# Position bias of a sparse attention: read in row order from a skewed memory copy and added by VectorE, instead of added by a product with an exchange matrix

## Chip, cores and metric
One core of a Trainium2 chip runs the whole program. The metric is the device time of one execution in microseconds. The kernel before takes 4268.71 us, the median of three runs (4267.6 to 4273.99).

## What is computed
Three transformer-like blocks run one after the other on 256 positions of width 2048, in float32. The change is in the attention of the second block: 16 heads, 4 key/value heads, 256 queries and 256 keys. A small "index" network scores every key for every query, and only the 64 best keys of a query stay in the softmax. A bias that depends on the distance between query and key, and on the head, is added to the scores:

```python
_, idx = lax.top_k(score, top_k)                      # top_k = 64
logits = einsum('bqgrd,bqngd->bqgrn', qg, k_sel) * (HEAD_DIM ** -0.5)
bucket = rel_bucket(q_pos[None, :, None] - idx)       # 32 buckets of the distance
bias = rel_bias[bucket]                               # (32, 16 heads)
logits = where(valid, logits + bias, -1e30)
p = softmax(logits, axis=-1)
```

The kernel keeps all 256 keys and adds a mask of 0 or -1e30 in place of the gather.

## The kernel before, in words
Nearly all of the work is products of activations with weights that are streamed from memory once. A weight matrix is cut into units of 256 columns (2 MB); a unit is loaded in two halves of 1 MB into a ring of four slots, so two units fit. `prefetch` on SyncE (SP) issues the load of a half as soon as `quarters_done` says that the slot's old content is used up (L155). A unit is worked off in four quarters. For each, ScalarE (ACT) rounds the weights to float32r in one of two buffers `w_hi` (`round_weights`, L193, 128x1024), VectorE (DVE) makes the remainder `ring_r` (`rest_of_weights`, L199), and TensorE (PE) does 16 products with `w_hi` and 8 with the remainder (L250 or L253). ACT copies each finished unit out of PSUM (L406). ACT rounds two quarters ahead of PE: while PE works on quarters 2 and 3 of a unit, ACT rounds quarters 0 and 1 of the next one. Other work is written between the quarters of such a `side` product, so that it runs beside the weights.

Every engine runs its own instructions strictly in order and waits on semaphores; the order is that of the Python code. Stages are `nc.Block()`s; the next begins on all engines when all have ended the last.

**The index stage** (`sparse_attention`, from L2106). PE makes the bias as a function of distance, `bvec`, 16 heads x 512 distances (L2120), ACT copies it to 16 partitions of the arena (L2140), SP writes it to the DRAM tensor `bias_scratch` (L2110), waits for that write, and reads it back twice, 8 heads each, as 128 partitions x 8 heads x 384 values (L2114): partition p gets the row shifted by p. Only after this SP comes to `side.sp`, the loads of the third and later units of `sgu_u`, the side product of this stage; its first two units lie in the ring from the stage before. PE meanwhile does 16 index products of 64x256 (L2131): four, unit 0, six, unit 1, the last six, and then units 2 to 7. ACT passes each index product through a Relu (L2145), and after its work for units 0 and 1 (which ends with rounding quarters 0 and 1 of the following unit) goes on with the next Relus. DVE sums the Relus with weights (L2164, L2166), then does the top-k in eight rounds (L2176, L2179) with its part of the units between them.

**The attention stage** (`attention`, L913). The bank of head h in PSUM is filled by `qk(h, ps)`; the transposed probabilities have one bank, the output another. PE's order for head h is: scores of head h+1 (L2192, L2194), one quarter of the side product `sgu_v`, the four transposes of head h (L954, after DVE's `p_done`), one more quarter, the two products with V (L963, after ACT's copy of the transposes). DVE's order: reciprocal and scaling of head h (L1002, L1004), copy of the output of head h-1 (L996), `maximum(h + 1)` (L982 adds the mask to the scores from PSUM, L984 reduces), then two quarters of L199. ACT's order: exponentials of head h+1 (L1026), L193 for a quarter, the copy of the transposes of head h (L1045), L193 for another quarter; in every second head, the copy of the finished unit (L406) goes ahead of that last L193. Since the rows that come back from `bias_scratch` run in reverse order over the partitions, `qk` adds the bias by a product with the 128x128 exchange matrix (L2194), accumulated in PSUM on top of Q K (L2192).

## Time and profile before

| | |
|---|---|
| median of three runs | 4268.71 us |
| the profiled execution, its own time | 4270.07 us |
| its span, first to last instruction | 4268.3 us |
| PE matmul busy | 3945.4 us, 92% |
| PE weight load busy | 3849.3 us, 90% |
| DVE busy | 2482.2 us, 58% |
| ACT busy | 1752.6 us, 41% |
| DMA, mean over the span | 150 GB/s |
| mean granted clock of TensorE | 0.963 of full speed |

Times in the rows are in us from the start of the span; the profiled execution is 1.77 us longer than its span. The index stage runs from 1693 to 1800 us, the attention stage from 1800 to 1945 us; both are a small part of the whole, so what the change does is read in those two stretches and not in the shares of the span. A float32 product of 256 columns shows as two MATMUL records.

### The profile page before, as it was taken

What the parts mean: (1) busy time and instruction counts of PE and PEld (TensorE: products, weight loads), DVE (VectorE), ACT (ScalarE), POOL (GpSimd) and SP (SyncE); (2) the same over time, 40 slices, a digit from 0 to 9 for tenths busy, and PEclk for the clock granted to TensorE, in tenths of its full rate; (3) what the DMA queues carried; (4) which work ended last, traced back from release to release, by engine and by line L of the source; (5) the groups of instructions that cost most, each with busy time, mean ns of one, the idle gap of its engine ahead of it and who ended that gap; (6) DMA issues with size and microseconds to landing.
All of it is one profiled execution on the core that took longest, in us unless ns stands there. A gap on an engine that the chain in (4) does not pass through costs nothing. (4 is left out here: it accounts for less than half of the span.)

```text
span 4268.3 us, 87471 instructions
## 1 busy us (share of the span) xinstructions
PE 3945.4 (92%) x36378; PEld 3849.3 (90%) x36378; DVE 2482.2 (58%) x3458; ACT 1752.6 (41%) x2224; POOL 0.2 (0%) x4
## 2 busy tenths in 40 slices
PE   7999999889898998996898999999898899988998
PEld 7999999889898898996898999999898788888898
DVE  4789764875545653556555545455645655565454
ACT  3434443435444443444344444343344333344543
POOL 0000000000000000000000000000000000000000
PEclk9999999899999998998999999999999999999999
DMA  4545444235444545433354555555554311134453
GB/s 173 177 164 185 159 150 168 99 115 173 146 168 140 193 167 171 159 125 140 131 195 158 180 184 181 183 183 182 177 171 155 110 42 42 42 110 130 148 169 138
DMA packets 99246, 638.54 MB, mean 150 GB/s; under 512 B 11136, under 2 KB 14592, under 8 KB 28224
## 3 DMA queue, kind: packets, MB, share of 16 engines
q1 hardware_dynamic: 98976, 634.65, 43.0%
q8 instruction: 205, 3.36, 0.3%
q14 instruction: 65, 0.53, 0.0%
HBM read 626.18 MB, written 8.42 MB: 149 GB/s over the span
## 5 line engine op out<-in xcount | busy, mean ns | idle before, releaser
L253 PE MATMUL ps_gemm<-arena_r,w_hi 128*128 128x256 f32 x16576 | 2223.2, 287 | 133.9 <-ACT w_hi L193 56.4
L253 PEld LDWEIGHTS ps_gemm<-arena_r,w_hi 128*128 128x128 f32 x16576 | 2105.7, 195 | 155.3 <-issue 89.9
L199 DVE TENSOR_TENSOR ring_r<-ring,w_hi 128x1024 fp32r<-128x1024 f32 (+3 forms) x1264 | 1417.0, 1126 | 1172.1 <-ACT w_hi L193 1160.0
L193 ACT ACTIVATE w_hi<-ring 128x1024 fp32r<-128x1024 f32 (+3 forms) x1264 | 1228.9, 978 | 1277.8 <-PE ps_gemm L253 1039.3
L253 PE MATMUL ps_gemm<-arena_r,ring_r 128*128 128x256 f32 x8288 | 1199.5, 286 | 47.6 <-DVE ring_r L199 46.9
L253 PEld LDWEIGHTS ps_gemm<-arena_r,ring_r 128*128 128x128 f32 x8288 | 1088.5, 194 | 57.8 <-DVE ring_r L199 55.4
L250 PE MATMUL ps_gemm<-w_hi,arena_r 128*128 128x256 f32 (+1 forms) x1408 | 192.4, 288 | 1.0 <-ACT w_hi L193 0.9
L1092 DVE SCALAR_TENSOR_TENSOR arena<-arena,vecs (+15 forms) x480 | 192.9, 470 | 0.0
L250 PEld LDWEIGHTS ps_gemm<-w_hi,arena_r 128*128 128x128 f32 x1408 | 179.6, 195 | 2.8 <-ACT w_hi L193 1.8
L406 ACT ACTIVATE arena<-ps_gemm 128x512 f32 (+2 forms) x99 | 59.1, 597 | 244.1 <-PE ps_gemm L253 190.7
L427 ACT ACTIVATE act_tmp<-ps_gemm 128x512 f32<-128x512 f32 x70 | 41.7, 596 | 158.1 <-PE ps_gemm L253 158.1
L1681 ACT ACTIVATE arena<-ps_gemm 128x512 f32<-128x512 f32 (+2 forms) x72 | 39.4, 547 | 158.0 <-PE ps_gemm L1609 100.5
L250 PE MATMUL ps_gemm<-ring_r,arena_r 128*128 128x256 f32 (+1 forms) x704 | 102.2, 284 | 0.0
L1609 PE MATMUL ps_gemm<-arena 64*64 64x64 f32 x2176 | 80.8, 222 | 15.0 <-DVE arena L1722 9.8
L250 PEld LDWEIGHTS ps_gemm<-ring_r,arena_r 128*128 128x128 f32 x704 | 93.1, 195 | 0.3 <-DVE ring_r L199 0.3
L1609 PEld LDWEIGHTS ps_gemm<-arena 64*64 64x64 f32 x2176 | 71.2, 136 | 23.5 <-issue 17.0
L1609 PE MATMUL ps_aux<-arena 64*64 64x64 f32 x2176 | 79.4, 221 | 3.7 <-DVE dve_tmp L1775 1.9
L447 DVE TENSOR_TENSOR arena<-ps_gemm,arena 128x512 f32 x48 | 33.2, 692 | 80.5 <-PE ps_gemm L253 80.5
L1609 PEld LDWEIGHTS ps_aux<-arena 64*64 64x64 f32 x2176 | 71.7, 137 | 6.0 <-DVE dve_tmp L1775 2.0
L470 DVE TENSOR_TENSOR arena<-act_tmp 128x512 f32 x32 | 22.1, 692 | 75.3 <-ACT act_tmp L427 75.3
L378 ACT ACTIVATE arena_r<-arena (+1 forms) x66 | 41.7, 632 | 40.7 <-DVE arena L461 25.0
L1681 ACT ACTIVATE arena<-ps_aux 128x512 f32<-128x512 f32 (+2 forms) x72 | 37.9, 526 | 49.9 <-PE ps_aux L1609 39.4
(319 smaller groups left out, 2267.7 us busy)
## 6 DMA issues: line engine op xcount, KB each, us to landing
ring<-in_ff SPq DMA_DIRECT2D x128, 1024.0 KB, 5.2
ring<-in_w_out SPq DMA_DIRECT2D x48, 1024.0 KB, 5.2
ring<-in_gate SPq DMA_DIRECT2D x32, 1024.0 KB, 4.9
ring<-in_conv_a SPq DMA_DIRECT2D x16, 1024.0 KB, 5.0
ring<-in_conv_b SPq DMA_DIRECT2D x16, 1024.0 KB, 4.9
ring<-in_gla_v SPq DMA_DIRECT2D x16, 1024.0 KB, 5.0
ring<-in_conv_z SPq DMA_DIRECT2D x16, 1024.0 KB, 5.0
ring<-in_conv_out SPq DMA_DIRECT2D x16, 1024.0 KB, 4.9
```

The source lines that it names most:

```text
L193: nc.scalar.activation(w_hi[q % 2][:, 0:size], ring[slot][:, part], ACT.Copy).then_inc(hi_ready, 1)
L199: nc.vector.tensor_tensor(ring_lo[slot][:, part], ring[slot][:, part], w_hi[q % 2][:, 0:size].bitcast(F32), ALU.subtract).then_inc(lo_read ...
L250: mm = nc.tensor.matmul(bank[:, 0:cols], r[:, kk, c * P:(c + 1) * P], w[:, k * cols:(k + 1) * cols], start=start, stop=stop)
L253: mm = nc.tensor.matmul(bank[0:cw, 0:T], w[:, k * cols + c * cw:k * cols + (c + 1) * cw], r[:, kk, :], start=start, stop=stop)
L378: nc.scalar.activation(s.chunks(s.split[0], i2, j), s.chunks(s.dst, i2, j), ACT.Copy).then_inc(split_hi, 1)
L406: nc.scalar.activation(d, ps, ACT.Copy, scale=s.scale).then_inc(bank_free, 1)
L427: a = nc.scalar.activation(tmp[slot][:, :, :], ps, f)
L447: nc.vector.tensor_tensor(d, ps, d, ALU.add).then_inc(bank_free, 1)
L470: last = nc.vector.tensor_tensor(d, t, t, ALU.mult)
L1092: x = nc.vector.scalar_tensor_tensor(out=ch(CV, cc, lag, T), in0=ch(U, cc, 0, T - lag), scalar=w, in1=ch(CV, cc, lag, T), op0=ALU.mult, op ...
L1609: x = mm(out[R, c * CH:(c + 1) * CH], lhs[R, c, :], rhs[R, c, :], start=True, stop=True)
L1681: cp = lambda o, i: nc.scalar.activation(o, i, ACT.Copy)
```

## The change
The write to DRAM now takes every head's row of 512 values 128 times: copy p starts at element p * (16 * 512 + 1) of a scratch of 129 rows. SP reads row p of that scratch at a fixed offset of 127, so partition p gets its row shifted the other way, in the order of the queries. No exchange matrix is needed: it is no longer loaded, its products leave `qk`, and `maximum` adds the bias on DVE in two additions from PSUM (one per half of the queries), waits for them, and adds the mask in a third operation from SBUF to SBUF.

```diff
@@ attention, maximum(h)
-                            link(nc.vector.tensor_tensor(pbuf[:, h % 2, :, :], ps, mask, ALU.add))
+                            for t in range(TT):
+                                x = nc.vector.tensor_tensor(pbuf[:, h % 2, t, :], ps[:, t, :], bias(h, t), ALU.add)
+                            link(x)
+                            link(nc.vector.tensor_tensor(pbuf[:, h % 2, :, :], pbuf[:, h % 2, :, :], mask, ALU.add))
@@ sparse_attention
-            exch = sb("exchange", [P, P])
-                     loads=(("bucket_onehot", onehot), ("rel_bias", rel[:, :]), ("exchange", exch[:, :]),
+                     loads=(("bucket_onehot", onehot), ("rel_bias", rel[:, :]),
-            scratch = nc.dram_tensor("bias_scratch", (NH, 512), F32, kind="Internal").ap()
+            ROW = NH * 512
+            scratch = nc.dram_tensor("bias_scratch", (P + 1, ROW), F32, kind="Internal").ap()
@@ sync, index stage
                     sp.wait_ge(act_b, 1)
-                    sp.dma_start(scratch, bvec).then_inc(dma_b, 16)
+                    skewed = bass.AP(tensor=scratch.tensor, offset=scratch.offset, ap=[[512, NH], [ROW + 1, P], [1, 512]])
+                    sp.dma_start(skewed, bvec.rearrange("h (a z) -> h a z", a=1).broadcast_to([NH, P, 512])).then_inc(dma_b, 16)
                     sp.wait_ge(dma_b, 16)
                     for k in range(2):
-                        src = bass.AP(tensor=scratch.tensor, offset=scratch.offset + 8 * k * 512, ap=[[1, P], [512, 8], [1, 384]])
+                        src = bass.AP(tensor=scratch.tensor, offset=scratch.offset + 8 * k * 512 + P - 1, ap=[[ROW, P], [512, 8], [1, 384]])
                         sp.dma_start(RBv[k], src).then_inc(dma_b, 16)
                     side.sp(sp)
@@ qk
-                    nc.tensor.matmul(ps[:, t * T:(t + 1) * T], Q[:, h, t * P:(t + 1) * P], KI[:, h // (NH // NKV), :], start=True, stop=False)
-                    off = P * (1 - t)
-                    mm = nc.tensor.matmul(ps[:, t * T:(t + 1) * T], exch[:, :], RBv[h // 8][:, h % 8, off:off + T], start=False, stop=True)
+                    mm = nc.tensor.matmul(ps[:, t * T:(t + 1) * T], Q[:, h, t * P:(t + 1) * P], KI[:, h // (NH // NKV), :], start=True, stop=True)
                 return mm
+
+            def bias(h, t):
+                off = P * (1 - t)
+                return RBv[h // 8][:, h % 8, off:off + T]
```

SP's queue in the index stage, before and with the change (the sizes are partitions x copies x elements; "waits" names the semaphore):

```order
246 L2110 DMA bias_scratch<-arena 16x512 [waits s11_bias_copied]
247 L2114 DMA arena<-bias_scratch 128x8x384 [waits s11_bias_moved]
248 L2114 DMA arena<-bias_scratch 128x8x384
249 L168 UNCONDITIONAL_BRANCH
250 L168 ISA
251 L155 ISA [waits quarters_done]
252 L155 DMA ring<-in_sgu_u 128x2048
```

```order
245 L2114 DMA bias_scratch<-arena 16x128x512 [waits s11_bias_copied]
246 L2118 DMA arena<-bias_scratch 128x8x384 [waits s11_bias_moved]
247 L2118 DMA arena<-bias_scratch 128x8x384
248 L168 UNCONDITIONAL_BRANCH
249 L168 ISA
250 L155 ISA [waits quarters_done]
251 L155 DMA ring<-in_sgu_u 128x2048
```

The order is the same; the write is 128 times as large, and both reads and the first load of `sgu_u` stand behind the wait for it.

VectorE in the attention stage, from `maximum` of head 1 to that of head 2 (`ps_aux` holds the scores, `arena` the probabilities, the bias and the mask, `ring_r` the remainder of the weights):

```order
1082 L982 TENSOR_TENSOR arena<-ps_aux,arena 128x512
1083 L984 TENSOR_REDUCE small<-arena 128x2
1084 L199 TENSOR_TENSOR ring_r<-ring,w_hi 128x1024 x2
1085 L1002 RECIPROCAL small<-small 128x2
1086 L1004 TENSOR_SCALAR arena<-arena,small 128x256 x2
1087 L996 COPY arena<-ps_aux 128x256
1088 L982 TENSOR_TENSOR arena<-ps_aux,arena 128x512
```

```order
1083 L983 TENSOR_TENSOR arena<-ps_aux,arena 128x256 x2
1084 L985 TENSOR_TENSOR arena<-arena 128x512
1085 L987 TENSOR_REDUCE small<-arena 128x2
1086 L199 TENSOR_TENSOR ring_r<-ring,w_hi 128x1024 x2
1087 L1005 RECIPROCAL small<-small 128x2
1088 L1007 TENSOR_SCALAR arena<-arena,small 128x256 x2
1089 L999 COPY arena<-ps_aux 128x256
1090 L983 TENSOR_TENSOR arena<-ps_aux,arena 128x256 x2
```

`maximum` was one addition and the reduction; it is now two additions of 256 columns, one of 512, and the reduction. The rest of VectorE's order stands as it was. On TensorE the L2194 products leave each head's scores and nothing else moves.

## Rows read from the trace of the kernel before

**Rows 1.** Page, part 1: busy us, share of the span, instructions.
```profile
PE 3945.4 (92%) x36378; PEld 3849.3 (90%) x36378; DVE 2482.2 (58%) x3458; ACT 1752.6 (41%) x2224; POOL 0.2 (0%) x4
```

**Rows 2.** Timeline of SP's queue: start us, us, engine, line, operation, out<-in, count.
```profile
1695.60 0.32 SPq L2110 DMA_DIRECT2D bias_scratch<-arena  x1
1697.18 1.00 SPq L2114 DMA_DIRECT2D arena<-bias_scratch  x2
1703.66 70.98 SPq L155 DMA_DIRECT2D ring<-in_sgu_u  x12
```

**Rows 3.** Stretches, write of the bias: us, busy (x), clock, DMA share, GB/s.
```profile
1696.40:1696.50 0.10, 0.10 (x4) 0.00 (x0) 0.00 (x0) 0.10 (x2) 0.00 (x0) 0.50 0.75 143
1696.50:1696.60 0.10, 0.10 (x4) 0.00 (x0) 0.00 (x0) 0.10 (x2) 0.00 (x0) 0.50 0.38 82
1696.60:1696.70 0.10, 0.10 (x2) 0.00 (x0) 0.08 (x1) 0.10 (x1) 0.00 (x0) 0.50 0.21 62
1696.70:1696.80 0.10, 0.10 (x2) 0.00 (x0) 0.10 (x1) 0.10 (x1) 0.00 (x0) 0.50 0.13 41
```

**Rows 4.** Stretches, reading the bias back, with one half of a unit.
```profile
1698.10:1709.50 11.40, 11.40 (x97) 11.24 (x97) 4.21 (x5) 3.41 (x4) 0.00 (x0) 1.00 1.01 366
1698.50:1706.00 7.50, 7.50 (x65) 7.50 (x64) 2.69 (x3) 2.64 (x3) 0.00 (x0) 1.00 1.06 374
```

**Rows 5.** Timeline, index stage, from unit 1 to unit 2 of `sgu_u` (last bracket: idle before).
```profile
1720.06 1.06 ACT L193 ACTIVATE w_hi<-ring 128x1024 fp32r<-128x1024 f32 x1 [1.82 <-PE ps_gemm L253]
...
1723.85 0.60 ACT L406 ACTIVATE arena<-ps_gemm 128x512 f32<-128x512 f32 x1 [2.73 <-PE ps_gemm L253]
...
1724.34 1.05 ACT L193 ACTIVATE w_hi<-ring 128x1024 fp32r<-128x1024 f32 x1
...
1725.71 0.97 PE L2131 MATMUL ps_aux<-arena 64*128 64x256 f32 x4 [0.84 <-ACT arena L2145]
...
1726.61 2.17 PE L253 MATMUL ps_gemm<-arena_r,w_hi 128*128 128x256 f32 x16
...
1735.44 1.22 PE L253 MATMUL ps_gemm<-arena_r,ring_r 128*128 128x256 f32 x8 [0.90 <-DVE ring_r L199]
```

**Rows 6.** Stretches, granted clock (the number before the DMA share) after an idle time.
```profile
1693.00:1698.00 5.00, 4.90 (x15) 2.51 (x16) 1.35 (x4) 1.97 (x5) 0.00 (x0) 0.50 0.03 7
1698.00:1703.00 5.00, 5.00 (x43) 5.00 (x43) 1.86 (x3) 1.19 (x3) 0.00 (x0) 0.98 0.97 340
```

**Rows 7.** Timeline, attention: TensorE's weight loads in the scores of a head.
```profile
1821.14 0.41 PEld L2192 LDWEIGHTS ps_aux<-arena 128*128 128x128 f32 x2
...
1821.57 0.41 PEld L2194 LDWEIGHTS ps_aux<-arena,exchange 128*128 128x128 f32 x2
...
1822.01 0.41 PEld L2192 LDWEIGHTS ps_aux<-arena 128*128 128x128 f32 x2
...
1829.92 0.41 PEld L2192 LDWEIGHTS ps_aux<-arena 128*128 128x128 f32 x2
```

**Rows 8.** Timeline, attention: the chain beside it, in two heads.
```profile
1820.69 0.60 ACT L406 ACTIVATE arena<-ps_gemm 128x512 f32<-128x512 f32 x1 [2.21 <-PE ps_gemm L250]
...
1824.46 0.68 DVE L982 TENSOR_TENSOR arena<-ps_aux,arena 128x512 f32<-128x512 f32 x1
...
1827.85 0.58 ACT L1045 ACTIVATE arena<-ps_aux 128x512 f32<-128x512 f32 x1
...
1829.15 0.74 PEld L963 LDWEIGHTS ps_aux<-arena 128*128 128x128 f32 x4
...
1835.45 0.58 ACT L1045 ACTIVATE arena<-ps_aux 128x512 f32<-128x512 f32 x1
...
1837.92 0.74 PEld L963 LDWEIGHTS ps_aux<-arena 128*128 128x128 f32 x4
```

**Rows 9.** Timeline, index stage: VectorE operations nearest to the new ones.
```profile
1730.74 0.76 DVE L2176 MAX8 small<-arena 128x8 f32<-128x256 f32 x2
...
1778.07 0.69 DVE L2185 TENSOR_TENSOR arena<-arena,causal 128x512 f32<-128x512 f32 x1
```

More of the change, by code:

```diff
@@ L910, in _, with attention @@
                         x.then_inc(normed, 1)
-        def attention(nh, qk, v, o, pbuf, ptbuf, mask=None, side=None, gate=None, split=None):
+        def attention(nh, qk, v, o, pbuf, ptbuf, mask=None, bias=None, side=None, gate=None, split=None):
             (qk_done, mx_done, exp_done, p_done, chain, tr_done, trc_done, o_done, oc_done) = stage_sems(
@@ L2191, in qk @@
                 for t in range(TT):
-                    nc.tensor.matmul(ps[:, t * T:(t + 1) * T], Q[:, h, t * P:(t + 1) * P], KI[:, h // (NH // NKV), :], start=True, stop=False)
-                    off = P * (1 - t)
-                    mm = nc.tensor.matmul(ps[:, t * T:(t + 1) * T], exch[:, :], RBv[h // 8][:, h % 8, off:off + T], start=False, stop=True)
-                return mm
+                    mm = nc.tensor.matmul(ps[:, t * T:(t + 1) * T], Q[:, h, t * P:(t + 1) * P], KI[:, h // (NH // NKV), :], start=True, stop=True)
+                return mm
+            def bias(h, t):
+                off = P * (1 - t)
+                return RBv[h // 8][:, h % 8, off:off + T]
             PB = S[8][:, 0:4, :].rearrange("p (b t) s -> p b t s", b=2)
             PT = S[8][:, 4:8, :].rearrange("p (b t) s -> p b t s", b=2)
-            attention(NH, qk, lambda h, s: VN[:, s, (h // (NH // NKV)) * P:(h // (NH // NKV) + 1) * P], lambda h: Q[:, h, :], PB, PT, mask=MK,
+            attention(NH, qk, lambda h, s: VN[:, s, (h // (NH // NKV)) * P:(h // (NH // NKV) + 1) * P], lambda h: Q[:, h, :], PB, PT, mask=MK, bias=bias,
                       side=G("sgu_v", H, "copy", natural=True, dst=flat(S[7], 0, DC).rearrange("p (t n) -> p t n", t=TT)))
@@ L2409, in layout @@
     a["level_masks"] = m
-    a["exchange"] = (s + t == P - 1).astype(np.float32)
     a["causal_t"] = (s <= t).astype(np.float32)
```

## The prediction

> **What bounds the kernel now.** The page first: TensorE's matmuls are busy 92% of the span and its weight loads 90%, VectorE 58%, ScalarE 41% [rows 1]. So what takes time from TensorE's queue can count in full, and what goes to VectorE costs only where TensorE comes to wait for it. The change touches two stages out of 4268 us, so I read those stages in the timeline and leave the shares alone. In the index stage the reader is to see what SP does one after the other: write of the bias, 1.58 us later the two reads, then the loads of `sgu_u` [rows 2]. In the attention stage TensorE has no gap: every head's scores begin 8.78 us after those of the head before (1821.14 and 1829.92) [rows 7], while ScalarE and VectorE run a chain beside it that ends shortly before TensorE needs it [rows 8].
>
> **The write of the bias.** It grows from 16 x 512 to 16 x 128 x 512 values of 4 bytes, 4.19 MB, still out of 16 partitions. The rate is not known; two kinds of rows bound it. The same 16 partitions moved their 32 KB in four tenths of a microsecond, at 143, 82, 62 and 41 GB/s, mean 82 [rows 3]. The reads of the bias, rows of 1.5 KB into 128 partitions, ran at 374 GB/s [rows 4]. The lower end is nearer: same source, same size of piece. But its mean holds a start and a tail, which a long transfer hardly has, so I take the middle of its mean and its peak, 112 GB/s: 4.19 MB in 37.4 us. The bounds are 51.1 us (82 GB/s) and 11.2 us (374 GB/s), with 29.3 us (143 GB/s) between them.
>
> The Trainium skill has two rules here that speak against each other. "SBUF — State Buffer", section Door 1, says that partitions 0 to 15 reach 4 of 16 ports and measured 104 GB/s; by its figure the estimate would be 40 us and the sum 3 us higher, and the four rows agree with it so far as 32 KB can. "DMA: Bandwidth & Descriptors", in the section on why a semaphore rises by 16, lets a transfer whose slowest dimension is 16 run on all 16 engines, which by itself points at full rate; that is the first rival.
>
> **What stands behind it.** SP waits for the write, then issues the reads and only then the first load of `sgu_u`. In the trace the write is issued at 1695.60, its data starts at 1696.40 and ends at 1696.80, and the reads are issued at 1697.18 [rows 2, 3]: 0.8 + 0.4 = 1.2 us beside the data. With the change the reads are issued at 1695.60 + 1.2 + 37.4 = 1734.2. From their issue to the end of the traffic of both reads and one 1 MB half of a unit took 12.3 us (1697.18 to 1709.50) [rows 2, 4]. The same bundle, with 0.6 us to land (from the 0.4 us above, a little more for its size), puts the first half of unit 2 at 1747.1.
>
> Who waits for it: ScalarE rounds quarter 0 of unit 2 at 1720.06 [rows 5], so its instruction now stands 27 us. Queued behind it on ScalarE are the copy of unit 1, the rounding of quarter 1 and the Relus of the last six index products. TensorE can make four of these products and then stands at the fifth, as unit 2 is written behind them; VectorE's top-k waits too. Before, the copy of unit 1 came at 1723.85, only after TensorE's unit 1, and the rounding of quarter 1 at 1724.34 [rows 5]. Now they follow at once: 1747.1 + 1.06 + 0.5 = 1748.7, 24.3 us later. From there the chain is as before (last index products 1725.71, unit 2 at 1726.61), so **TensorE begins unit 2 24.3 us late**. In general the delay is the time of the data less 13.1 us, and nothing below that. After it the loads run ahead again; every later step of the stage moves with it.
>
> The clock: after TensorE had stood for 11.9 us, its granted clock was 0.50 over the 5 us from 1693 (1.2 GHz of the two levels 1.2 and 2.4), with the engine busy 4.90 us, and 0.98 in the next 5 us [rows 6]. A restart after 25 us should cost as much: half of 5 us, 2.5. But in the third quarter of unit 2 TensorE waits 0.90 us for VectorE's top-k anyway [rows 5]. Net +1.6 us.
>
> **The attention, TensorE's side.** An exchange product holds the weight loads for 0.43 us (1821.57 to 1822.01, the next load of L2192) [rows 7]. Two in each of 16 heads go: 32 x 0.43 = 13.8 us, 0.86 per head. In head 0 and 1 at the lower clock they cost more, but that stretch at half speed then falls on the product behind them, so I count no more.
>
> **The attention, VectorE's side.** Its new addition of 512 columns from SBUF to SBUF costs what the old one from PSUM did: 0.69 in L2185 against 0.68 in L982 [rows 8, 9]. New are two additions of 256 columns from PSUM and one more wait on VectorE's own semaphore. No row has just these. Below: two MAX8 of 256 columns, one behind the other, 0.76 [rows 9]; above, two additions each as long as the one of 512, 1.37 [rows 8]. I take the first, as the count of columns is the same, and 0.04 for the wait: +0.80 us per head, 12.8 in all, none of it on TensorE.
>
> Where the cover ends: the chain runs through `maximum`, the exponentials, a rounding and the copy of the transposes (L1045), for which TensorE's V product (L963) waits. In a head that ends a weight unit the copy of the unit goes ahead of the chain; L1045 ends at 1828.43 and L963 begins at 1829.15, 0.72 us of slack. In the other head it is 1837.92 - 1836.03 = 1.89 us [rows 8]. The chain grows by 0.80 and TensorE's path from one to the other shrinks by 0.86, together 1.66. The first kind falls short by 0.94 us, the second still has 0.23. Eight heads of the first kind: 7.5 us of new idle time on TensorE, given back from the 13.8. **The attention gains 6.3 us.** Bounds: 13.8 if VectorE's additions are hidden, 0 or a loss of a few us if a pair costs 1.37 (0.61 more per head, 9.8 in all, so -3.5).
>
> The load of the exchange matrix that goes (64 KB, issued among other constants) had nobody waiting; zero, and if its cover is gone, zero too, since it is removed. ScalarE issues what it did.
>
> **Sum.** +24.3 + 1.6 - 6.3 = +19.6 us. Against the profiled execution, 4270.07 + 19.6 = 4289.7; that one stands 1.4 us above the median of the runs, so for the median I say 4268.7 + 19.6 = **4288.3 us**.
>
> **Rivals.**
> - *The write runs at full rate.* The 16 partitions are no limit, 16 engines take a row each, and the 4.19 MB go at 374 GB/s. For it: the reads do this with pieces of 1.5 KB [rows 4], and the four rows of the write are a first microsecond. Against it: at its peak the write had 143 GB/s and a DMA share of 0.75, so its pieces were on the engines and slow [rows 3]. Data 11.2 us, less than 13.1, so no delay and no restart; the attention's 6.3 stays: 4262.4 us, not slower. It decides from 17.8 us on (236 GB/s), where 4.7 us of delay and 1.6 of clock eat the gain. Chance 0.10.
> - *VectorE takes the whole gain.* The write is as forecast, but a pair of additions costs 1.2 us or more, or the chain binds in all heads: +25.9, 4294.6 us, to 4298.1 at the bound of -3.5. For it: VectorE's chain has 0.72 us in every second head. Against: the MAX8 pair. Chance 0.15.
> - *The write is as slow as its short row or slower*, 82 GB/s: delay 38.0, 4268.7 + 38.0 + 1.6 - 6.3 = 4302.0 us. For it: that is the mean measured. Against: the tail in it. Chance 0.10.
> - *The write at its short row's peak*, 143 GB/s: delay 16.2, 4280.2 us; with all of the 13.8 kept, 4272.7. Chance 0.07.
> - The forecast, 95 to 130 GB/s with the attention gaining 3 to 9 us, 4281 to 4298 us, has the remaining 0.58.
>
> **Numbers.** A measurement of this kernel can tell about 0.2%, 8.5 us, from no change. Slower by more: the forecast, the second and third rival, and most of the fourth, 0.87. Within 0.2%: the first rival nearly whole, a little of the fourth, 0.10. Faster: only full rate and the whole 13.8 together (4254.9), 0.03. The range 4276 to 4305 leaves out the first rival, the lower end of the fourth and the slowest tail of the third.
>
> **What the profile after would show.** The reads issued 38 us behind the write (10 to 12 if the first rival holds); DMA near 110 GB/s in between; TensorE idle from about 1725 to 1750, released by a Relu, behind ScalarE's rounding, which waits for a load of `sgu_u`; clock 0.5 for some 5 us after it. In the attention, no L2194, heads 8 to 9 us apart in alternation (7.9 and 8.9), mean about 8.4, with L963 waiting for L1045 in every second. I am wrong if the write lands within 18 us, if TensorE does not stand in the index stage, or if the attention stage does not shorten.

## The result and the profile after

The changed kernel takes 4296.34 us in the median of 5 runs (4288.51 to 4300.65), the kernel before 4268.39 us in 5 runs on the same chip. The ratio is 1.0063, with a 95% interval of 1.0048 to 1.0077: 28 us slower. The forecast was 4288.3 us, in a range of 4276 to 4305; sign and range hold, the point is 8 us low. The profiled execution took 4299.61 us, its span is 4297.8 us.

The page, part 1, of the changed kernel, and its line on memory:

```profile
PE 3939.4 (92%) x36314; PEld 3843.0 (89%) x36314; DVE 2493.7 (58%) x3490; ACT 1752.1 (41%) x2224; POOL 0.2 (0%) x4
HBM read 626.12 MB, written 12.58 MB: 149 GB/s over the span
```

TensorE has 6.0 us less work than in [rows 1] and the kernel is longer all the same: the time is in idle stretches, and the shares don't show where. SP's queue in the index stage does (start us, us, engine, line, operation, out<-in, count):

```profile
1694.59 0.33 SPq L2114 DMA_DIRECT2D bias_scratch<-arena  x1
1737.62 1.00 SPq L2118 DMA_DIRECT2D arena<-bias_scratch  x2
```

From the issue of the write to that of the reads it is 43.03 us, where [rows 2] had 1.58. What the write moved meanwhile, and what the engines did, is in the stretches of 10 us (length; busy time of TensorE, its weight loads, VectorE, ScalarE, GpSimd; granted clock; DMA share; GB/s):

```profile
1700.00:1710.00 10.00, 9.18 (x76) 8.60 (x74) 3.65 (x4) 3.97 (x6) 0.00 (x0) 1.00 0.93 103
1710.00:1720.00 10.00, 9.98 (x79) 9.65 (x80) 6.09 (x9) 3.79 (x7) 0.00 (x0) 1.00 0.93 104
1720.00:1730.00 10.00, 3.74 (x31) 3.16 (x29) 0.00 (x0) 0.00 (x0) 0.00 (x0) 0.88 0.92 101
1730.00:1740.00 10.00, 0.00 (x0) 0.00 (x0) 0.00 (x0) 0.00 (x0) 0.00 (x0) 0.50 0.68 86
1740.00:1750.00 10.00, 0.00 (x0) 0.00 (x0) 0.00 (x0) 0.00 (x0) 0.00 (x0) 0.50 1.06 393
1750.00:1760.00 10.00, 6.03 (x31) 5.38 (x32) 6.93 (x13) 5.60 (x10) 0.00 (x0) 0.58 0.78 324
```

The write holds 92 to 93% of the DMA engines' time and moves 101 to 104 GB/s; the reads and the weights behind it move 393 GB/s at a share of 1.06. All three engines stand for more than 20 us. The same place in the timeline of the instructions (the last bracket is the idle time before, and its releaser); it answers to [rows 5]:

```profile
1722.61 1.13 PE L2135 MATMUL ps_aux<-arena 64*128 64x256 f32 x8
1751.15 1.06 ACT L193 ACTIVATE w_hi<-ring 128x1024 fp32r<-128x1024 f32 x1 [34.05 <-DMA ring<-in_sgu_u]
1752.12 0.58 ACT L406 ACTIVATE arena<-ps_gemm 128x512 f32<-128x512 f32 x1
1752.60 1.05 ACT L193 ACTIVATE w_hi<-ring 128x1024 fp32r<-128x1024 f32 x1
1753.97 1.49 PE L2135 MATMUL ps_aux<-arena 64*128 64x256 f32 x4 [30.22 <-ACT arena L2149]
1755.39 3.50 PE L253 MATMUL ps_gemm<-arena_r,w_hi 128*128 128x256 f32 x16
```

ScalarE's rounding waits for a load of `sgu_u`; TensorE makes its index products and then stands 30.22 us on a Relu of ScalarE's that is queued behind the rounding. Unit 2 begins at 1755.39. Its first 16 matmuls take 3.50 us, in [rows 5] 2.17.

The attention, of TensorE the V products of four heads (L963), then VectorE's `maximum` of one, which answers to [rows 8]:

```profile
1847.52 1.07 PE L963 MATMUL ps_aux<-arena 128*128 128x256 f32 x4
1856.30 1.13 PE L963 MATMUL ps_aux<-arena 128*128 128x256 f32 x4 [0.68 <-ACT arena L1048]
1864.31 1.06 PE L963 MATMUL ps_aux<-arena 128*128 128x256 f32 x4
1873.08 1.13 PE L963 MATMUL ps_aux<-arena 128*128 128x256 f32 x4 [0.68 <-ACT arena L1048]
```

```profile
1842.65 0.75 DVE L983 TENSOR_TENSOR arena<-ps_aux,arena 128x256 f32<-128x256 f32 x2
1843.43 0.69 DVE L985 TENSOR_TENSOR arena<-arena 128x512 f32<-128x512 f32 x1
```

Heads are 8.78 and 8.01 us apart in turn, where [rows 7] have 8.78 each. Every second V product waits 0.68 us for ScalarE's copy of the transposes (L1048 here, L1045 before). The stretch of the whole stage, from the first scores to the first load of the next stage, before and after in this order:

```profile
1800.33:1945.19 144.86, 142.29 (x1024) 136.45 (x1024) 76.99 (x128) 62.57 (x121) 0.00 (x0) 0.99 0.34 118
```

```profile
1829.28:1967.74 138.46, 130.63 (x960) 125.03 (x960) 88.45 (x160) 61.76 (x121) 0.00 (x0) 0.99 0.35 123
```

TensorE's busy time falls by 11.66 us, its idle time rises from 2.57 to 7.83, and the stage is 6.40 us shorter.

From the same timelines of SP comes a ledger. Times between marks, in us; the marks are the write's issue, the first scores of the attention, the first load of the gating stage (`in_sgu_g`), the residual's next load, `head_ones`, the spill of the RWKV gate and its reload, and the first output. Both kernels ran a second time for their profile alone (e10, e11, below), and the two profiles of each agree.

| stretch | before | again | change | again | difference of the first two profiles |
|---|---|---|---|---|---|
| index stage | 104.7 | 104.7 | 134.7 | 134.7 | +30.0 |
| attention | 144.9 | 144.9 | 138.5 | 138.7 | -6.4 |
| gating | 250.4 | 250.4 | 250.5 | 249.8 | +0.1 |
| to `head_ones` | 855.5 | 855.5 | 859.0 | 859.1 | +3.5 |
| to the spill | 304.5 | 304.5 | 304.6 | 304.5 | 0 |
| RWKV scan | 409.0 | 409.1 | 412.4 | 412.5 | +3.4 |
| to the output | 492.1 | 492.0 | 492.1 | 492.1 | 0 |

The sum is +30.6 us against the write's issue, which itself came 1.0 us earlier in the profiled execution: 29.6, where the two profiled times differ by 4299.61 - 4270.07 = 29.5. (That 1.0 us is scatter: in the second profiles the write was issued at 1694.19 before and at 1695.10 with the change.) The forecast had the first two lines and not the 6.9 us of the rest. The first two repeat to 0.3 us. The rest need not be as large in other executions: the two profiled executions of the change, 4299.61 and 4299.81 us, are near the top of its five, 4288.51 to 4300.65, and the medians of both kernels differ by 28.0.

### The profile page after: what moved, and what is told of

The parts are those of the page before. It is cut to its first block and busy times, and to the rows that moved or that the text cites. A ratio compares the mean times of both kernels' runs of the same rounds, so it can differ in the third digit from the quotient of the medians.

```text
span 4297.8 us, 87374 instructions
## 1 busy us (share of the span) xinstructions
PE 3939.4 (92%) x36314; PEld 3843.0 (89%) x36314; DVE 2493.7 (58%) x3490; ACT 1752.1 (41%) x2224; POOL 0.2 (0%) x4
## 5 line engine op out<-in xcount | busy, mean ns | idle before, releaser
L470 DVE TENSOR_TENSOR arena<-act_tmp 128x512 f32 x32 | 22.2, 692 | 75.3 <-ACT act_tmp L427 75.3
```

Source lines behind the costliest of these rows:

```text
L470: last = nc.vector.tensor_tensor(d, t, t, ALU.mult)
```

## The experiments

**1. The other way to read a skewed bias, with the small write.** The attention is as in the change: no exchange products, three additions on VectorE. The write is again 16 x 512, in mirrored order, and VectorE reads its rows backwards. The diff is against the changed kernel.

```diff
-            ROW = NH * 512
-            scratch = nc.dram_tensor("bias_scratch", (P + 1, ROW), F32, kind="Internal").ap()
+            scratch = nc.dram_tensor("bias_scratch", (NH, 512), F32, kind="Internal").ap()
...
-                    skewed = bass.AP(tensor=scratch.tensor, offset=scratch.offset, ap=[[512, NH], [ROW + 1, P], [1, 512]])
-                    sp.dma_start(skewed, bvec.rearrange("h (a z) -> h a z", a=1).broadcast_to([NH, P, 512])).then_inc(dma_b, 16)
+                    sp.dma_start(scratch, bvec).then_inc(dma_b, 16)
...
-                        src = bass.AP(tensor=scratch.tensor, offset=scratch.offset + 8 * k * 512 + P - 1, ap=[[ROW, P], [512, 8], [1, 384]])
+                        src = bass.AP(tensor=scratch.tensor, offset=scratch.offset + 8 * k * 512 + 1, ap=[[1, P], [512, 8], [1, 384]])
...
-                return RBv[h // 8][:, h % 8, off:off + T]
+                x = RBv[h // 8][:, h % 8, P * t:P * t + T]
+                return bass.AP(tensor=x.tensor, offset=x.offset + T - 1, ap=[list(x.ap[0]), [-1, T]])
...
-    a["bucket_onehot"] = (np.arange(32)[:, None] == bucket[None, :]).astype(np.float32)
+    a["bucket_onehot"] = (np.arange(32)[:, None] == bucket[None, ::-1]).astype(np.float32)
```

> The attention change alone. The bias still comes in row order and VectorE adds it as in the changed kernel, but the write stays 32 KB: the distances are mirrored in the one-hot table, the reads have step 1 per partition as before, and VectorE reads its bias operand with step -1. My theory: the whole loss is the 4.19 MB write and the loads that stand behind it, and the attention stage gains 6.4 us. So the index stage is as before (reads issued 1.6 us after the write, no idle time of TensorE from 1725 to 1755), the attention stage 138.5 us instead of 144.9, and the time 4262 us. Rival (VectorE's additions cost something elsewhere too, or the backward operand is slow): 4268 us or more, and an addition over 0.5 us.

Measured: 4268.51 us (11 runs), before 4268.99 (25 runs), ratio 1.0002, interval 0.9993 to 1.0011. The index stage took 104.7 us as before and the attention 139.0, so the gating stage began 5.9 us sooner behind the write's issue. TensorE's waits in the attention (engine, tile, line, releaser: us in all, times, longest):

```profile
PE ps_aux L963 <- ACT arena L1048: 5.7, 8, 1.0
```

The pair of additions takes no longer for the backward step. By lines and forms (busy us, mean ns, idle before):

```profile
L983 DVE TENSOR_TENSOR arena<-ps_aux,arena 128x256 f32<-128x256 f32 x32 | 11.9, 415 | 2.2 <-PE ps_aux L2194 2.2
L985 DVE TENSOR_TENSOR arena<-arena 128x512 f32<-128x512 f32 x16 | 11.1, 692 | 0.5
```

So without the large write the 28 us are gone, and the attention's gain is there where it arises. It is not there at the end: from the first load of the gating stage to the output this profile has 2324.4 us and the one of before 2311.6. That is 12.8 us more in stages that the edit does not touch. How much of it is typical this profile can't say: its execution took 4275.85 us, 7.3 above the median of its 11 runs. By the medians, 0.5 us faster in all with 5.9 gained by then, 5.4 of the 5.9 us are eaten. Experiments 10 and 11 take that up.

**2. The kernel before with the large write beside it.** The write goes to a tensor that nobody reads, and SP waits for it. The diff is against the kernel before.

```diff
+                    big = nc.dram_tensor("bias_big", (P + 1, NH * 512), F32, kind="Internal").ap()
+                    skewed = bass.AP(tensor=big.tensor, offset=big.offset, ap=[[512, NH], [NH * 512 + 1, P], [1, 512]])
                     sp.dma_start(scratch, bvec).then_inc(dma_b, 16)
-                    sp.wait_ge(dma_b, 16)
+                    sp.dma_start(skewed, bvec.rearrange("h (a z) -> h a z", a=1).broadcast_to([NH, P, 512])).then_inc(dma_b, 16)
+                    sp.wait_ge(dma_b, 32)
...
```

> The write alone. The kernel before, with the 4.19 MB skewed write added behind its small one (into a tensor that nobody reads), and SP waiting for both; the exchange product stays. My theory: the index stage loses 29 to 31 us as in the changed kernel, the attention stage stays at 144.9 us, the time is that of the changed kernel plus 6.4, 4298 to 4304 us. Rival (the reads from a scratch spread over 4 MB are what is slow, or the loss is in the attention): below 4290 us.

Measured: 4302.98 us (4 runs), ratio 1.0078, interval 1.0063 to 1.0093, so +34 us. SP's queue:

```profile
1694.96 0.42 SPq L2113 DMA_DIRECT2D bias_big<-arena  x1
1738.12 1.01 SPq L2117 DMA_DIRECT2D arena<-bias_scratch  x2
```

43.16 us from issue to reads, and TensorE's first scores at 1829.39 where the change has 1829.28. So the write and its wait cost the whole loss and more. The change lies 6.6 us below this kernel, and its attention gives 6.4. From the gating stage's first load to the output this profile has 2316.0 us, 4.4 more than before, though VectorE's work and the attention's length (144.9 us) are those of before: a loss in later stages doesn't need the new additions.

**3. The source rows spread over the partitions.** The 16 rows of the bias lie on partitions 0, 8, ... 120 (the table is repeated eight times, the product has 128 rows) and not on 0 to 15. Bytes, pieces and destinations are the same. The diff is against the changed kernel.

```diff
-                    sp.dma_start(skewed, bvec.rearrange("h (a z) -> h a z", a=1).broadcast_to([NH, P, 512])).then_inc(dma_b, 16)
+                    sp.dma_start(skewed, bvec[0:P:8, :].rearrange("h (a z) -> h a z", a=1).broadcast_to([NH, P, 512])).then_inc(dma_b, 16)
...
-                    nc.tensor.matmul(psa[0:NH, 3, :], rel[:, :], onehot, start=True, stop=True).then_inc(pe_b, 1)
+                    nc.tensor.matmul(psa[:, 3, :], rel[:, :], onehot, start=True, stop=True).then_inc(pe_b, 1)
...
```

> The same write, 16 rows copied 128 times each with the same skewed destination, but the 16 source rows lie on partitions 0, 8, ..., 120 instead of 0 to 15 (the bias table is loaded with every head eight times, so the product gives every row on eight partitions). My theory: the rate is set by how many SBUF ports the source partitions reach; these reach twice as many, so the write takes 20 to 22 us at about 205 GB/s, the delay is 8 to 9 us instead of 30, and the time about 4275 us. Rival (the destination is what is slow: rows at 4-byte offsets in DRAM, or the 2 KB pieces): still 43 us at 100 GB/s and 4296 us.

Measured: 4278.24 us (10 runs), ratio 1.0021, interval 1.0012 to 1.0030. SP's queue, and a stretch in the write:

```profile
1694.58 0.66 SPq L2114 DMA_DIRECT2D bias_scratch<-arena  x1
1717.84 1.02 SPq L2118 DMA_DIRECT2D arena<-bias_scratch  x2
```

```profile
1700.00:1705.00 5.00, 5.00 (x44) 5.00 (x43) 2.04 (x2) 1.84 (x2) 0.00 (x0) 1.00 0.96 198
```

23.26 us in place of 43.03, 198 GB/s in place of 103, at nearly the same DMA share (0.96 and 0.93). The engines were on their pieces all the time in both; it is the partitions that the pieces come from that set their speed. 18 us of the 28 go. The rest is more than was expected: TensorE's unit 2 begins 42.35 us behind the write's issue, 11.3 later than before, where 8 to 9 were expected.

**4. The loads ahead of the wait.** SP issues the loads of units 2 and 3 right behind the write, and only then waits for it. The diff is against the changed kernel.

```diff
+                    for g in (side.g0 + 2, side.g0 + 3):
+                        for half in range(2):
+                            sp.wait_ge(quarters_done, 4 * g + 2 * half - 6)
+                            load_half(sp, g, half)
                     sp.wait_ge(dma_b, 16)
...
-                    side.sp(sp)
+                    prefetch(sp, side.g0 + 2, side.n - 2)
```

> The changed kernel, but SP issues the loads of units 2 and 3 of the side product before it waits for the write; the wait, the reads and the other loads follow. Theory A (a load takes its turn behind the write's pieces in the DMA engines' queues): the loads land only when the write ends, about 1738 to 1742, so only the two reads no longer stand ahead; TensorE's unit 2 starts 9 to 12 us earlier than in the changed kernel, 4285 us. Theory B (only SP's wait is what delays them, and the engines have room for the loads beside a write at 100 GB/s): they land within 10 us or so of their issue, no idle time in the index stage, 4262 to 4265 us.

Measured: 4286.67 us (8 runs), ratio 1.0036, interval 1.0026 to 1.0047. The loads are issued, and ScalarE waits none the less (SP's queue; ScalarE's timeline; a stretch):

```profile
1701.27 20.65 SPq L155 DMA_DIRECT2D ring<-in_sgu_u  x4
1736.89 5.97 SPq L2122 DMA_DIRECT2D arena<-bias_scratch  x2
```

```profile
1739.40 1.06 ACT L193 ACTIVATE w_hi<-ring 128x1024 fp32r<-128x1024 f32 x1 [23.42 <-DMA ring<-in_sgu_u]
```

```profile
1720.00:1730.00 10.00, 2.62 (x22) 2.04 (x20) 0.00 (x0) 0.00 (x0) 0.00 (x0) 0.83 0.93 104
```

The first load was issued at 1701.27 and used at 1739.40, 38 us later, and with loads and write both outstanding the core moved 104 GB/s, no more than the write alone. The reads of the bias were issued 43.47 us behind the write (43.03 in the change), so the loads took next to nothing from it. They stand behind the write's pieces. All of this went through SP's queue; loads from another engine's queue were not tried. What the order of the issues gives is the 10.4 us for which SP and the reads of the bias kept the loads back after the write had landed (attention 124.3 us behind the write's issue, 134.7 in the change).

**5. The small write, with ScalarE's copy first.** Experiment 1, and in the masked attention ScalarE copies the transposes before it rounds or copies for the unit beside it. The diff is against experiment 1.

```diff
-                        if side:
+                        if side and mask is None:
                             beside(side.act_part, act, h, 0)
                         act.wait_ge(tr_done, h + 1)
...
                         if gate is not None and h:
                             rounded(h - 1)
+                        if side and mask is not None:
+                            beside(side.act_part, act, h, 0)
                         if side:
                             beside(side.act_part, act, h, 1)
```

> e1 (small write, bias added by VectorE) with ScalarE's order in the attention turned: the copy of the transposed probabilities comes before the rounding of the next quarter instead of behind it, for the attention with a mask only. My theory: TensorE's only waits there are for this copy (0.7 us in every second head), because the chain of VectorE and ScalarE has no slack left; with the copy 0.95 us earlier the waits go and the stage shortens by 5 to 6 us more, to about 132.5 us (heads 7.9 us apart). The time falls by as much against e1, to 4262 us, or a few us less if the later stages give some back through a lower granted clock as they did in e1. Rival (the chain is a closed loop that binds at its own length): TensorE waits elsewhere, for a rounding, and the stage stays near 138 us.

Measured: 4266.32 us (11 runs), before on that chip 4271.88 (19 runs), ratio 0.9987, interval 0.9978 to 0.9996. It is the fastest kernel of this study, though by less than the 0.2% that was taken as the bound for telling two kernels apart. TensorE's wait for the copy:

```profile
PE ps_aux L963 <- ACT arena L1048: 1.7, 7, 0.2
```

1.7 us where experiment 1 had 5.7, and the attention 136.7 us where it had 139.0. Of 4.0 us of waits the stage got 2.3; TensorE's busy time there rose from 130.7 to 132.3 us, and why is open. The 5 to 6 us that were expected could not come from waits of 5.7 of which 1.7 stay.

**6. The copies without the skew.** Copy p begins at p x 8192 elements and not at p x 8193, so each of its pieces begins on a round address. With this the bias is read from the wrong places; work and traffic stay. The diff is against the changed kernel.

```diff
-                    skewed = bass.AP(tensor=scratch.tensor, offset=scratch.offset, ap=[[512, NH], [ROW + 1, P], [1, 512]])
+                    skewed = bass.AP(tensor=scratch.tensor, offset=scratch.offset, ap=[[512, NH], [ROW, P], [1, 512]])
```

> The changed kernel with its write from partitions 0 to 15, but copy p starts at p * 8192 elements instead of p * 8193, so that every 2 KB piece lands aligned in DRAM; the bias that is read back is then wrong. My theory (the source ports set the rate): still 41 to 43 us, time as the changed kernel, 4294 to 4297 us. Rival (the 4-byte offsets of the destination cost a part): the write lands in 35 us or less.

Measured: 4298.94 us (4 runs), ratio 1.0061, interval 1.0046 to 1.0077.

```profile
1696.25 0.33 SPq L2114 DMA_DIRECT2D bias_scratch<-arena  x1
1739.28 1.00 SPq L2118 DMA_DIRECT2D arena<-bias_scratch  x2
```

43.03 us, to the hundredth that of the change. The skewed addresses cost nothing at this rate, which the source sets. Whether they would cost something in a write at full rate is not shown.

**7. Half of the write.** Experiment 2 with 64 copies, 2.1 MB. The diff is against experiment 2.

```diff
-                    skewed = bass.AP(tensor=big.tensor, offset=big.offset, ap=[[512, NH], [NH * 512 + 1, P], [1, 512]])
+                    skewed = bass.AP(tensor=big.tensor, offset=big.offset, ap=[[512, NH], [NH * 512 + 1, 64], [1, 512]])
...
-                    sp.dma_start(skewed, bvec.rearrange("h (a z) -> h a z", a=1).broadcast_to([NH, P, 512])).then_inc(dma_b, 16)
+                    sp.dma_start(skewed, bvec.rearrange("h (a z) -> h a z", a=1).broadcast_to([NH, 64, 512])).then_inc(dma_b, 16)
```

> e2 (kernel before, exchange product kept, plus a big write) with 64 copies instead of 128: 2.1 MB. My theory: the write lands after 21 to 22 us, the index stage loses its data time less 13 us and a restart, 8 to 10 us. If later stages run at a lower granted clock whenever the program is shifted, the median is 13 to 15 us above the kernel before; if the extra 5 us seen in e1 and e2 came from VectorE's additions or from the size of the write, it is 8 to 10 us above.

Measured: 4282.56 us (9 runs), ratio 1.0026, interval 1.0016 to 1.0036, 10.7 us above before; the gating stage begins 10.5 us later behind the write's issue than before. The reads are issued at 1715.88, 22.66 us behind the small write's issue, and the stretch in between moved 103 GB/s:

```profile
1695.00:1715.00 20.00, 19.16 (x152) 18.25 (x152) 9.96 (x14) 8.41 (x15) 0.00 (x0) 0.98 0.92 103
```

Half of the bytes takes half of the time, and costs a third of it: 10.5 us against the 30.1 of experiment 2 by the same mark. The first part of the wait is covered, as the forecast says, but less of it than its "time of the data less 13.1". By that rule unit 2 should begin 22.66 - 1.2 - 13.1 = 8.4 us late. It began 11.3 late (1735.54 - 1693.22 = 42.32 us behind the issue, before 31.01), since ScalarE's rounding came 15.4 us behind the reads, where the change has 13.5. The attention began 12.2 us late, which misses the 8 to 10 that were expected. The mark at the gating stage hides 1.7 of it: the granted clock was full from the attention's first product on here, where before it was 0.50 for part of the first two heads' scores, and the stage took 143.2 us in place of 144.9.

**8. The changed kernel with ScalarE's copy first.** The edit of experiment 5 on the change.

> The changed kernel as it is, with ScalarE's order turned as in e5. One look: the write still lands 43 us after its issue and TensorE begins unit 2 29 to 30 us later than before; the attention stage takes 132.5 us instead of 138.5, the time about 4290 us.

Measured, a single run: 4295.47 us. The attention took 136.1 us, 2.4 less than in the change, and TensorE waited 1.7 us for the copy:

```profile
PE ps_aux L963 <- ACT arena L1048: 1.7, 7, 0.3
```

The edit does in the change what it does with the small write, and as there it is less than half of the 6 us that were expected. 2.4 us are no measure of time from a single run, so the stage's length stands for it.

**9. The kernel before with ScalarE's copy first.** Nothing but that edit.

> The kernel before, with ScalarE's probability copy (L1048's line) ahead of the index unit's rounding in the attention, and nothing else. Theory A (the 0.68 us waits of TensorE on that copy are a loss of its own that the bias change only brought out more often: 1.0 us in the kernel before, 5.7 us in the variant with the small write): the order is worth little here, 0 to 3 us less than the kernel before, since TensorE waits for the copy only about once or twice in the kernel before; the 4 to 5 us that the small write with this order gains then need both edits. Rival B (the order is what gained, and the bias sum added nothing): as fast as the small write with this order, about 5 us less than the kernel before.

Measured: 4269.58 us (11 runs), before 4270.54 (15 runs), ratio 0.9999, interval 0.9990 to 1.0008; the attention 144.86 us, exactly that of before. With the exchange products TensorE's queue is long enough to cover the copy in either order. The order counts only once they are gone, so experiment 5 needed both edits.

**10 and 11. Both kernels again, for their profiles.** No edit.

> The kernel before once more, for its profile alone. From the issue of the first load of the gating stage to the issue of the output its first profile has 2311.6 us, the seven variants 2308.9 to 2324.4 and the changed kernel 2318.6. Theory A (the changed kernel loses about 7 us in stages that it does not touch because they begin later): this profile too has 2309 to 2313 us there. Rival B (that stretch scatters from run to run by as much, and the first profile of before was at its low end): it has any value from 2309 to 2324 us, and the next changed profile as well.

> The changed kernel once more, for its profile alone. Theory A (a shift of the later stages costs them about 7 us): 2317 us or more from the issue of the first load of the gating stage to the issue of the output. Rival B (scatter): as often 2309 to 2315. The stages ahead of it repeat in both theories: the write 43 us, and the first load of the gating stage issued 22 to 23 us later than in the kernel before.

Measured: 4268.63 and 4299.81 us. From the gating stage's first load to the output 2311.5 and 2318.0 us, against 2311.6 and 2318.6 the first time, and 2311.7 in experiment 9. The stretches repeat to 0.7 us at most. So the 6.5 to 7 us are there in both profiled executions of the change. That every execution has them is not shown, as these two took nearly the same time (4299.61 and 4299.81 us), while one of the change's five took 4288.51 at a mean granted clock of 0.961, where the profiled one has 0.958. Such a run must have lost less in some stage.

Where they lie, by stretches of 10 us at two places behind the residual's load (10 to 20 and 110 to 120 us after it). Before:

```profile
2205.60:2215.60 10.00, 8.54 (x59) 8.55 (x60) 6.20 (x8) 3.81 (x4) 0.00 (x0) 0.83 0.31 101
2305.60:2315.60 10.00, 9.41 (x67) 9.44 (x68) 9.42 (x14) 4.71 (x6) 0.00 (x0) 0.82 0.10 16
```

The change, at the same places of the program:

```profile
2228.23:2238.23 10.00, 7.53 (x42) 7.54 (x43) 4.77 (x6) 2.14 (x3) 0.00 (x0) 0.66 0.12 52
2328.23:2338.23 10.00, 8.29 (x50) 8.32 (x51) 9.40 (x15) 5.03 (x5) 0.00 (x0) 0.65 0.01 2
```

The granted clock is 0.66 and not 0.83, 0.65 and not 0.82: 17 fewer matmuls in each. At both places TensorE has stood or just stands for a few us; its clock goes to 1.2 GHz and comes back to 2.4, and in the change it comes back later in the program, after more of the next matmuls. In stretches of 1 us at the first place, TensorE works from 2207.1 and has the full clock from about 2210.2 before, 3.1 us; with the change it works from 2230.7 and has it from about 2236.2, 5.5 us. Each costs 10 x 0.17 = 1.7 us, both 3.4, which is the 3.5 of that stretch. In the RWKV scan the same count, of the clock missing to its full value over stretches of 1 us, gives 10.2 us before and 13.6 after, and that stretch is 3.4 us longer. So what the ledger has left is time at the lower clock around idle times that both kernels have.

Why the clock comes back later there is open, and one profile can't decide it. Experiment 3, whose gating stage begins 4.3 us later, has 2308.9 us from there on, less than before; but that execution (4271.73 us) is the fastest of its ten, 6.5 us below their median, as the profile of experiment 1 is one of the slowest of its eleven. The medians are the better witness. Each kernel's difference from before in the medians, less its difference at the gating stage's first load against the write's issue, leaves 4.4 us for the change, 5.4 for experiment 1, 3.3 to 4.7 for experiments 2, 3, 4, 6 and 12, 2.7 for experiment 5, 0.2 for experiment 7 and -0.9 for experiment 9 (the scatter of the write's own issue is in these). So most of these edits cost some 3 to 5 us behind the stages that they touch, and two cost nothing. That the shift of the later stages does it is neither shown nor ruled out.

**12. The source on more partitions of another pattern.** The 16 rows on partitions 0, 4, ... 28 and 64, 68, ... 92, written in two transfers of 8 rows. The diff is against experiment 3.

```diff
-                    skewed = bass.AP(tensor=scratch.tensor, offset=scratch.offset, ap=[[512, NH], [ROW + 1, P], [1, 512]])
-                    sp.dma_start(skewed, bvec[0:P:8, :].rearrange("h (a z) -> h a z", a=1).broadcast_to([NH, P, 512])).then_inc(dma_b, 16)
-                    sp.wait_ge(dma_b, 16)
+                    for k in range(2):
+                        skewed = bass.AP(tensor=scratch.tensor, offset=scratch.offset + 8 * k * 512, ap=[[512, 8], [ROW + 1, P], [1, 512]])
+                        sp.dma_start(skewed, bvec[64 * k:64 * k + 32:4, :].rearrange("h (a z) -> h a z", a=1).broadcast_to([8, P, 512])).then_inc(dma_b, 16)
+                    sp.wait_ge(dma_b, 32)
...
```

> The changed kernel with its 16 source rows on partitions 0, 4, ... 28 and 64, 68, ... 92, written in two transfers of 8 rows, the same 4.19 MB to the same places. Rows so far: 103 GB/s from partitions 0 to 15 (43.0 us to the reads), 200 GB/s from partitions 0, 8, ... 120 (23.3 us). Theory A (the rate goes with how widely the source partitions lie over the ports; by the Trainium skill, SBUF - State Buffer, Door 1, the three sets reach 4, 8 and 16 ports, so this one should double again): 350 to 400 GB/s as the reads have, the reads issued 12 to 14 us behind the write, no standing time of TensorE in the index stage, the gating stage 5 to 7 us earlier than in the kernel before against the write's issue, and the median, like that of the small write, within 3 us of the kernel before. Rival B (another limit at 200 GB/s, of the pieces of 2 KB written to DRAM or of 8 rows in a transfer): 21 to 24 us to the reads and a median of 4275 to 4282 us as with 8 partitions apart, or slower if a transfer of 8 rows has only half of the engines and both do not run together.

Measured: 4280.37 us (10 runs, 4270.85 to 4290.48), ratio 1.0022, interval 1.0012 to 1.0032; 25.08 us from the write's issue to the reads. A stretch in the write:

```profile
1700.00:1705.00 5.00, 5.00 (x44) 5.00 (x43) 1.77 (x2) 2.08 (x2) 0.00 (x0) 1.00 0.54 192
```

Theory A's time did not come, and B's did, but not for a limit of 200 GB/s on the pieces. The DMA share is 0.54, as if half of the engines were at work all the time (the trace doesn't name them). Divided by the engines that the share stands for (192 / (16 x 0.54) = 22.2 GB/s each) they were as fast as those of the weights' loads (393 / (16 x 1.06) = 23.2), while experiment 3 has 198 / (16 x 0.96) = 12.9 and the change 103 / (16 x 0.93) = 6.9. The simplest reading is that the wider source took the brake off the engines, and a transfer of 8 rows set only 8 of them to work. All 16 engines on such a source was not tried.

## Why the prediction was right, and where it was off

- **"+24.3 us" for the start of unit 2.** Right in mechanism, short in size. Against the write's issue unit 2 begins at 1755.39 - 1694.59 = 60.80 us, before at 31.01: +29.8. The term mis-sized is the write's rate. The forecast took 112 GB/s, the middle between mean and peak of four rows of 0.1 us [rows 3], because it held the mean of 82 for a matter of start and tail; the write ran at 101 to 104. Write and landing took 43.0 us in place of 38.6, 4.4 of the 5.5 that were missing. The rest is the bundle behind it, 13.5 us from the reads to ScalarE's rounding in place of 12.9, and 0.4 from there to unit 2. The page "SBUF — State Buffer" of the Trainium skill, section Door 1, has 104 GB/s for partitions 0 to 15, and the prediction's estimate by it was 40 us. The trace agrees: 103 GB/s, and 43.0 us with issue and landing. Experiment 3 agrees with its table of ports too: partitions 0, 8, ... 120 reach 8 ports by it, not 4, and had 198 GB/s.
- **"The order is as before: SP waits, reads, loads."** The chain was seen as it is (ScalarE's rounding on the load, TensorE on a Relu behind it). Experiment 4 corrects what could be read into it: SP's order is worth some 10 us and the rest stands even with the loads issued before the wait, since they queue behind the write's pieces. "The time of the data less 13.1 us" was too good as well: with the reads' issue less 1.2 us as the data's time, the part covered was 12.0 us in the change, 10.7 in experiment 3 and 10.2 in experiment 7.
- **"Net +1.6 us" for the clock.** Too much: from unit 2 to the attention it is 73.9 us after and 73.7 before. The first group of 16 matmuls took 1.3 us longer, and the stage gave most of it back: TensorE's idle time in the stretch fell from 4.1 to 3.2 us, the wait of 0.9 for VectorE among it. This is a miss of 1.4 us, in the other direction than the first.
- **"The attention gains 6.3 us."** Measured 6.4, and that it is so near is luck: two errors cancel. 32 exchange products were worth 11.7 us of TensorE's time and not 13.8 (0.36 each, not the 0.43 between two weight loads [rows 7]). In return TensorE waits 0.66 us in eight heads, 5.3 in all, and not 0.94 and 7.5. That the waits would be on the copy of the transposes, in the heads that end a unit and in those alone, and that the heads would alternate, was right; the pair of additions took 0.75 us, its forecast 0.76.
- **What was missing: 6.9 us behind the attention.** The forecast had every later stage move as a whole. Two of five took 3.4 to 3.5 us more each in the profiled executions, at the lower clock (experiments 10 and 11). This is as large as the attention's whole gain. By the medians it is 4.4, and its cause is open.
- **The rivals.** Full rate is out: 103 GB/s at a share of 0.93. What led to it is the rule of "DMA: Bandwidth & Descriptors" of the Trainium skill, in the section on why a semaphore rises by 16, that a transfer whose slowest dimension is 16 can run on 16 engines. The shares agree with it: 16 rows had 0.93, and 8 rows, in experiment 12, 0.54. It says nothing of the engines' speed. That VectorE takes the whole gain is out by the 6.4 us; the write at 82 GB/s and at 143 by the same rate as the first.

As a sum: +29.8 (unit 2), +0.2 (its clock), -6.4 (attention), +6.9 (later stages), -1.0 (the write was issued earlier) = 29.5 in the profiled execution. The forecast's was 24.3 + 1.6 - 6.3 = 19.6. The medians differ by 28.0. That the result lies in the range owes something to the width of the range: the first three terms alone give 23.6, and nothing in the prediction stands for the rest.

## What to carry to other kernels

A broadcast by DMA out of 16 neighbouring partitions ran at a fraction of the reads' rate here (103 GB/s against 374), and what the same queue issued behind it waited for it, even without a wait on the semaphore. So cost it as its own bytes at that rate, and compare with the slack in front of the first consumer (10 to 12 us here) before you weigh what it saves elsewhere. To take work from the busiest engine first look at what that work covered: with it went the cover of a copy on ScalarE, and nearly half of the gain (5.3 of 11.7 us), and the kernel that kept most of the gain needed both the cheap form of the transfer and the other order on ScalarE. And don't add up gains of a few us from one profile each: executions of one kernel differed by as much here, so set the medians beside them.

## What the runs showed of the hardware that was not expected

- Speed of a write by its source partitions, same bytes and pieces of 2 KB: 0 to 15, 103 GB/s; 0, 8, ... 120, 198 GB/s; both at a DMA share above 0.9. A source of 8 rows, two transfers one behind the other, had 192 GB/s at a share of 0.54, which reads as half of the engines at the speed that they have in the weights' loads.
- Loads issued behind a slow write from the same queue do not run beside it: 104 GB/s in all, and 38 us from issue to use, where half a unit otherwise lands in 5.0.
- Copies that begin at multiples of 8193 and not 8192 elements of 4 bytes cost nothing in a write that its source holds to 103 GB/s (43.03 us against 43.03).
- VectorE reading an operand backwards cost nothing (415 ns for 256 columns, 416 forwards).
- Stages 500 and 1,700 us behind the edit were 3.5 and 3.4 us longer in both profiled executions of the change, as the lower granted clock covered more of TensorE's work there. Executions of one kernel differ in the same way: the five of the change took 4288.51 us at a mean granted clock of 0.961 up to 4300.65 at 0.958. What decides that is not settled.
